# One weight half of each expert subtracted on GpSimd instead of VectorE, in a decoder layer with 32 experts

## The chip, the cores and the metric

The kernel runs on one core of a Trainium2 chip. The metric is the device time of one launch in microseconds; a smaller number is better. The time of a kernel is the median of several launches.

## The reference, cut to what matters

One decoder layer in float32: 1024 tokens of width 1024, an input projection, dilated attention and a pooling mixer, their merge, and then a mixture of experts with 32 experts (4 groups of 8), two for each token. Only the last part bears on the change:

```python
def expert_block(args):
    xb, e = args                       # 128 token rows, their expert
    a = xb @ w_gate[e]                 # 1024 x 512
    bb = xb @ w_up[e]                  # 1024 x 512
    return (jax.nn.silu(a) * bb) @ w_down[e]   # 512 x 1024
```

The rows of an expert's tokens are gathered, run through the block, weighted by their gate and added back into the output.

## The kernel before, in words

The stages ahead of the experts take up to about 790 us of the span. The change lies in the last stage, `route_and_experts` (line 1654), and in the class `ExpertBlocks` (line 1469).

**Products in three passes.** A float32 product is made of three TensorE passes: each operand is split into an upper part (cast to fp32r) and a lower part (the number less its upper part), and upper x upper, lower x upper and upper x lower are accumulated (`three_passes`, line 104). So each weight has to be split on the chip. An expert has three matrices of 2 MB; each is handled in two halves of 1 MB, 128 partitions x 2048 float32. The halves are numbered h = 0 and 1 (gate), 2 and 3 (up), 4 and 5 (down).

**The way of one half.** SyncE loads it from HBM into `raw[h]` (`load`, line 1512), once the lower part of the same half of the expert before is done (`w_lo_done[h]`). ScalarE casts it into `w_hi[h]` (`w_upper`, line 1571), once it has landed and once TensorE has finished with the half of the expert before (`used[h]`). Then the lower part `w_lo[h]` is made from `raw[h]` and `w_hi[h]` by a subtraction, both inputs in SBUF (`w_lower`, line 1576, whose engine is an argument); it waits for `w_hi_done[h]` and counts up `w_lo_done[h]`. TensorE waits for `w_lo_done[h]` ahead of the half's 12 matmuls (`into_hidden`, line 1581; `down`, line 1628). There is one buffer of each kind for each half, so a half is reloaded for the next expert as soon as it is split.

**The order of the work on each engine** is written out by hand, as a `step` for expert i, in which the down product belongs to expert i-1:

- TensorE (line 1986): gate half 0 of i, turn of the hidden rows of i-1, gate half 1, down of i-1 (both halves), turn of the token rows of i+1, up half 0 (h = 2), up half 1 (h = 3).
- ScalarE (line 1784): cast of h = 4 of i-1, upper part of the hidden rows, cast of h = 5, cast of h = 2 of i, silu, cast of h = 3 of i, cast of h = 0 of i+1, copy of y of i-1, upper part of the token rows of i+1 (`x_upper`), cast of h = 1 of i+1.
- VectorE (lines 1917 and 1927): `hidden` of i-1 (line 1606), lower part of h = 4, `h_lower` (line 1625), lower part of h = 5, of h = 2 of i, of h = 3 of i, of h = 0 of i+1, `x_lower` (line 1568) of i+1, lower part of h = 1 of i+1. `hidden`, `h_lower` and `x_lower` have one input in PSUM and one in SBUF.
- GpSimd (line 1733): for each expert i the addition of y into the output (`add_y`, line 1537: a copy of 128 row numbers, a wait for the addition before and for ScalarE's copy of y, an indirect DMA), then the gather of the rows of expert i+4 (`gather`, line 1521: a copy of 128 row numbers and an indirect DMA).
- SyncE (line 1711): loads in the order gate of i, down of i-1, up of i, each behind its own wait, in one queue.

The token rows of i+1 come in before the gate product of i+1: TensorE waits for `x_lo_done` there, and for `hid_done` before it turns the hidden rows.

Of the kernel before, what the change touches and what calls it, by code (L numbers as in the profile page):

```python
# [36 lines left out]
E = NG * NE  # L37
# [1142 lines left out]
def wide(a, n):  # L1180

    return a.unsqueeze(len(a.shape)).to_broadcast([*a.shape, n])
# [471 lines left out]
def route_and_experts(nc, soft, r, w_gate, w_up, w_down, row_idx, gates, over, raw, h2_dram, out):  # L1654
# [7 lines left out]
    with ExitStack() as ctx:  # L1662
# [31 lines left out]
        x = ExpertBlocks(nc, m, soft, w_gate, w_up, w_down, h2_dram, out, row_idx, gate_rows, r.ident, raw, 2,  # L1694
                         psum, r.x1_stored)
        def beyond_main(eng, body):

            eng.wait_ge(count_ready, 1)
            n = eng.value_load(over[0:1, 0:1], min_val=0, max_val=MOST - 1)
            with eng.If(n > 0):  # L1700
                body(n)
# [3 lines left out]
        @block.sync  # L1705
        def _(sp):
            for h in range(raw.EARLY, 6):
                raw.load(sp, 0, h)
            sp.wait_ge(x.gathered[0], 16)

            def further(i):
                x.load(sp, i, i, (0,))
                x.load(sp, i - 1, i - 1, (2,))
                x.load(sp, i, i, (1,))

            x.load(sp, 1, 1, (0, 1))
            with sp.Fori(2, E) as i:
                further(i)
            x.load(sp, E - 1, E - 1, (2,))

            def overflow(n):
                sp.wait_ge(idx_ready, 2)
                with sp.Fori(1, n + 1) as j:
                    expert = sp.value_load(over[0:1, bass.ds(j, 1)], min_val=0, max_val=E - 1)
                    x.load(sp, j + (E - 1), expert, (0, 1, 2))
                stores_due = held_value(sp, n * 16 + 16 * E // 2)
                sp.wait_ge(x.stored[1], 16 * E // 2)
                sp.wait_ge(x.stored[0], stores_due)

            beyond_main(sp, overflow)  # L1730

        @block.gpsimd
        def _(pool):
            def cut_gates():

                link = Chain(pool, cut_chain)
                rest = gates[:].rearrange("p k t -> p (k t)")
                pool.wait_ge(gates_done, 1)
                for n in range(PIECES):
                    link(nc.gpsimd.tensor_copy(gate_piece[:, n], rest))  # L1740
                    if n < PIECES - 1:
                        link(nc.gpsimd.tensor_tensor(rest, rest, gate_piece[:, n], ALU.subtract))
                        link(nc.gpsimd.tensor_scalar(rest, rest, STEP, None, ALU.mult))
                pool.wait_ge(blank_read, 1)
                for n in range(PIECES):
                    nc.gpsimd.tensor_tensor(gate_hot[:, :, :, n * E:(n + 1) * E].rearrange("p k t e -> p (k t) e"),
                                            r.chosen[:].rearrange("p k t e -> p (k t) e"), wide(gate_piece[:, n], E),
                                            ALU.mult).then_inc(gates_cut, 1)

            nc.gpsimd.memset(blank, 0.0).then_inc(blanked, 1)  # L1750
            x.clear_rows(pool)
            for b in range(2):
                pool.wait_ge(r.h2_stored[b], 16 * TT // 2)
            pool.wait_ge(idx_ready, 1)
            x.gather(pool, 0, 0, 0)
            x.gather(pool, 1, 1, 1)
            cut_gates()
            x.gather(pool, 2, 0, 2)
            x.gather(pool, 3, 1, 3)
            x.add_y(pool, 0, 0, 0, 0, (1, 0))  # L1760
            x.gather(pool, 4, 0, 4)
            x.add_y(pool, 1, 1, 0, 1, (0, 1))
            x.gather(pool, 5, 1, 5)
            with pool.Fori(1, E // 2 - 2) as j:
                x.add_y(pool, j * 2, 0, j, j * 2, (1, j))
                x.gather(pool, j * 2 + 4, 0, j * 2 + 4)
                x.add_y(pool, j * 2 + 1, 1, j, j * 2 + 1, (0, j + 1))
                x.gather(pool, j * 2 + 5, 1, j * 2 + 5)
            for i in range(E - 4, E):
                x.add_y(pool, i, i % 2, i // 2, i, (1 - i % 2, (i + 1) // 2))  # L1770
            for b in range(2):
                pool.wait_ge(x.stored[b], 16 * E // 2)

            def overflow(n):
                pool.wait_ge(idx_ready, 2)
                with pool.Fori(1, n + 1) as j:
                    x.gather(pool, j + (E - 1), 0, j + (E - 1))
                    x.add_y(pool, j + (E - 1), 0, j + (E // 2 - 1), j + (E - 1), (0, j + (E // 2 - 1)))

            beyond_main(pool, overflow)  # L1780
# [56 lines left out]
        def _(dve):  # L1837
# [79 lines left out]
            def step(i, first=False, last=False):  # L1917
                if not first:
                    x.hidden(dve, i - 1)
                    x.w_lower(dve, i - 1, 4)  # L1920
                    x.h_lower(dve, i - 1)
                    x.w_lower(dve, i - 1, 5)
                if not first:
                    x.w_lower(dve, i, 2)
                    x.w_lower(dve, i, 3)

            def ahead(i, b):
                x.w_lower(dve, i, 0)
# [7 lines left out]
            for h in range(2, 4):  # L1936
                x.w_lower(dve, 0, h)
            step(0, first=True)
            ahead(1, 1)
            dve.wait_ge(gates_tabled, 1)  # L1940
            join_gates(gate_ps, slice(0, E), E)
            step(1)
            ahead(2, 0)
            step(2)
            ahead(3, 1)
            with dve.Fori(1, E // 2 - 1) as j:
# [162 lines left out]
```

## Time and profile before

| what | us |
|---|---|
| median of 3 runs | 1420.32 |
| lowest and highest of them | 1416.74, 1420.85 |
| the profiled execution | 1427.35 |
| its span, from first to last instruction | 1425.4 |
| granted TensorE clock, mean over the span | 0.977 of full speed |

The profiled execution took 1427.35 us, 2 us more than its span and 7 us more than the median of the runs; durations and starts below are from it. In the rows PE is TensorE, PEld its weight loads, DVE VectorE, ACT ScalarE, POOL GpSimd and SPq the queue of SyncE; L1578 is line 1578 of the kernel.

### The profile page before, as it was taken

Reading aid. Unit: us, or ns where it says so; the run is one execution under the profiler, and the core shown is the slowest. Engines: PE = TensorE matmul, PEld = TensorE weight load, DVE = VectorE, ACT = ScalarE, POOL = GpSimd, SP = SyncE. Lnnn points to the kernel's source line nnn. Section 1 sums busy time; section 2 is a strip of 40 time slices with the busy share of each in tenths; the row PEclk is TensorE's granted clock in tenths of the full one; section 3 lists DMA queues with packets and bytes.
Section 4 is the critical chain, followed back from the end, with each engine's and each line's share of the span. In section 5 each row is a group of like instructions: output and inputs, shape, how many; then the busy total and the mean of one; then the engine's idle time right before and its main releaser. Section 6 shows DMA issues by size and latency. Waiting matters only on the chain. (4 is left out here: it accounts for less than half of the span.)

```text
span 1425.4 us, 18607 instructions
## 1 busy us (share of the span) xinstructions
PE 1355.0 (95%) x6666; PEld 1108.3 (78%) x6666; DVE 835.5 (59%) x956; ACT 732.1 (51%) x821; POOL 329.4 (23%) x171
## 2 busy tenths in 40 slices
PE   8999999999999998999999799999999999999994
PEld 5778888888788887787888578887777787777773
DVE  4401111612256554655346788888888888888883
ACT  5412111222356665212343577777777777777772
POOL 0200000000084000000000523345445444455511
PEclk9999999999989999999999899999999999999997
DMA  5221111221200001343544689999999999999991
GB/s 223 82 103 67 50 53 44 89 97 70 100 18 31 1 0 45 114 147 122 172 169 156 218 316 369 369 370 365 365 355 370 366 373 368 367 356 355 360 329 51
DMA packets 74109, 284.20 MB, mean 199 GB/s; under 512 B 17488, under 2 KB 18896, under 8 KB 49488
## 3 DMA queue, kind: packets, MB, share of 16 engines
q1 hardware_dynamic: 59088, 256.31, 49.2%
q0 software_dynamic: 9216, 16.81, 4.8%
q10 hardware_dynamic: 5760, 10.49, 2.0%
q8 instruction: 28, 0.46, 0.1%
q14 instruction: 17, 0.14, 0.0%
HBM read 264.67 MB, written 35.65 MB: 211 GB/s over the span
## 5 line engine op out<-in xcount | busy, mean ns | idle before, releaser
L1578 DVE TENSOR_TENSOR moe_w_lo<-raw_early,moe_w_hi 128x2048 fp32r<-128x2048 f32 x128 | 292.6, 2295 | 54.1 <-ACT moe_w_hi L1574 54.1
L1574 ACT CAST moe_w_hi<-raw_early 128x2048 fp32r<-128x2048 f32 x128 | 243.5, 1908 | 63.1 <-DMA raw_early<-in_w_exp_gate_dram 41.9
L167 DVE TENSOR_TENSOR w_in_lo<-w_in_raw,w_in_hi 128x1024 f32 (+1 forms) x26 | 31.8, 1225 | 227.9 <-ACT w_in_hi L157 226.6
L1578 DVE TENSOR_TENSOR moe_w_lo<-raw_late,moe_w_hi 128x2048 fp32r<-128x2048 f32 x64 | 146.2, 2285 | 19.7 <-ACT moe_w_hi L1574 19.7
L106 PE MATMUL proj_acc_ps<-w_in_hi,h_hi 128*128 (+1 forms) x384 | 149.7, 390 | 0.0
L108 PE MATMUL proj_acc_ps<-w_in_lo,h_hi 128*128 (+1 forms) x384 | 149.4, 389 | 0.0
L107 PE MATMUL proj_acc_ps<-w_in_hi,h_lo 128*128 (+1 forms) x384 | 149.4, 389 | 0.0
L1574 ACT CAST moe_w_hi<-raw_late 128x2048 fp32r<-128x2048 f32 x64 | 122.3, 1911 | 0.0
L106 PE MATMUL moe_gate_ps<-moe_w_hi,moe_xt_hi 128*128 128x512 f32 x256 | 105.6, 413 | 4.3 <-DVE moe_gate_rows L1855 2.2
L1548 POOL DMA_INDIRECT out_dram<-moe_y,moe_out_row_of x32 | 61.4, 1918 | 206.2 <-ACT moe_y L1645 206.2
L106 PE MATMUL moe_y_ps<-moe_w_hi,moe_ht_hi 128*128 128x512 f32 x256 | 102.3, 400 | 2.1 <-DVE moe_ht_lo L1625 2.1
L106 PE MATMUL moe_up_ps<-moe_w_hi,moe_xt_hi 128*128 128x512 f32 x256 | 103.6, 405 | 0.0
L108 PE MATMUL moe_y_ps<-moe_w_lo,moe_ht_hi 128*128 128x512 f32 x256 | 101.9, 398 | 0.0
L107 PE MATMUL moe_y_ps<-moe_w_hi,moe_ht_lo 128*128 128x512 f32 x256 | 101.9, 398 | 0.0
L108 PE MATMUL moe_gate_ps<-moe_w_lo,moe_xt_hi 128*128 128x512 f32 x256 | 101.7, 397 | 0.0
L107 PE MATMUL moe_gate_ps<-moe_w_hi,moe_xt_lo 128*128 128x512 f32 x256 | 101.4, 396 | 0.0
L108 PE MATMUL moe_up_ps<-moe_w_lo,moe_xt_hi 128*128 128x512 f32 x256 | 101.0, 394 | 0.0
L107 PE MATMUL moe_up_ps<-moe_w_hi,moe_xt_lo 128*128 128x512 f32 x256 | 101.0, 394 | 0.0
L465 ACT ACTIVATE pair_staged<-proj_acc_ps 128x512 f32<-128x512 f32 x32 | 19.1, 598 | 135.1 <-PE proj_acc_ps L108 135.1
L106 PEld LDWEIGHTS proj_acc_ps<-w_in_hi,h_hi 128*128 128x128 f32 x384 | 72.1, 188 | 15.2 <-issue 0.2
L108 PEld LDWEIGHTS proj_acc_ps<-w_in_lo,h_hi 128*128 128x128 f32 x384 | 72.1, 188 | 14.9
L107 PEld LDWEIGHTS proj_acc_ps<-w_in_hi,h_lo 128*128 128x128 f32 x384 | 72.1, 188 | 14.9
(273 smaller groups left out, 2808.0 us busy)
## 6 DMA issues: line engine op xcount, KB each, us to landing
raw_early<-in_w_exp_gate_dram SPq DMA_DIRECT2D x64, 1024.0 KB, 13.4
raw_early<-in_w_exp_up_dram SPq DMA_DIRECT2D x64, 1024.0 KB, 13.3
raw_late<-in_w_exp_down_dram SPq DMA_DIRECT2D x64, 1024.0 KB, 12.0
w_in_raw<-in_w_in_dram SPq DMA_DIRECT2D x30, 512.0 KB, 3.5
merge_gate<-gates_scratch SPq DMA_DIRECT2D x32, 256.0 KB, 3.4
gates_scratch<-pair_staged ACTq DMA_DIRECT2D x24, 256.0 KB, 2.4
norm_x<-in_x_dram SPq DMA_DIRECT2D x8, 512.0 KB, 11.4
out_x<-in_x_dram SPq DMA_DIRECT2D x8, 512.0 KB, 6.0
```

The lines of the kernel that those rows point to most:

```text
L106: nc.tensor.matmul(out, a_hi, b_hi, start=first, stop=False)
L107: nc.tensor.matmul(out, a_lo, b_hi, start=False, stop=False)
L108: return nc.tensor.matmul(out, a_hi, b_lo, start=False, stop=last)
L167: eng.tensor_tensor(self.lo[:, c % 2, q * self.SL:(q + 1) * self.SL, :], self.raw[:, q % 2] if raw is None else raw, self.hi[:, c % 2, q * ...
L465: nc.scalar.activation(staged[:, t % 2, :], acc[t % 4][:], func).then_inc(evacuated, 1)
L1548: pool.indirect_dma_start(out=self.out, out_offset=bass.IndirectOffsetOnAxis(ap=self.out_row_of[b][:, 0:1], axis=0), in_=self.y[:, b, :], ...
L1574: self.nc.scalar.copy(self.w_hi[:, h, :], self.raw[h]).then_inc(self.w_hi_done[h], 1)
L1578: eng.tensor_tensor(self.w_lo[:, h, :], self.raw[h], self.w_hi[:, h, :].bitcast(F32), ALU.subtract).then_inc(self.w_lo_done[h], 1)
```

## The change

GpSimd makes the lower part of half h = 3 (the second half of the up matrix) for experts 1 to 31, ahead of `add_y` of the expert before; VectorE no longer does. For expert 0 VectorE still makes it.

```diff
@@ in the program of GpSimd
             x.gather(pool, 3, 1, 3)
+            x.w_lower(pool, 1, 3)
             x.add_y(pool, 0, 0, 0, 0, (1, 0))
             x.gather(pool, 4, 0, 4)
+            x.w_lower(pool, 2, 3)
             x.add_y(pool, 1, 1, 0, 1, (0, 1))
             x.gather(pool, 5, 1, 5)
             with pool.Fori(1, E // 2 - 2) as j:
+                x.w_lower(pool, j * 2 + 1, 3)
                 x.add_y(pool, j * 2, 0, j, j * 2, (1, j))
                 x.gather(pool, j * 2 + 4, 0, j * 2 + 4)
+                x.w_lower(pool, j * 2 + 2, 3)
                 x.add_y(pool, j * 2 + 1, 1, j, j * 2 + 1, (0, j + 1))
                 x.gather(pool, j * 2 + 5, 1, j * 2 + 5)
             for i in range(E - 4, E):
+                if i < E - 1:
+                    x.w_lower(pool, i + 1, 3)
                 x.add_y(pool, i, i % 2, i // 2, i, (1 - i % 2, (i + 1) // 2))
@@ in the step of VectorE
                 if not first:
                     x.w_lower(dve, i, 2)
-                    x.w_lower(dve, i, 3)
```

## Rows read from the trace of the kernel before

**Rows 1.** Page, the DMA line of the 40 slices of the span.
```profile
DMA  5221111221200001343544689999999999999991
```

**Rows 2.** Windows: stretch, length, PE, PEld, DVE, ACT, POOL busy, PEclk, DMA share, GB/s.
```profile
830.00:840.00 10.00, 10.00 (x49) 8.24 (x48) 10.00 (x6) 9.81 (x8) 3.31 (x2) 1.00 0.81 278
840.00:850.00 10.00, 10.00 (x46) 8.14 (x46) 8.08 (x6) 6.04 (x5) 2.14 (x2) 1.00 0.98 359
1000.00:1100.00 100.00, 97.79 (x444) 77.36 (x443) 85.61 (x48) 75.56 (x55) 48.62 (x22) 1.00 1.01 366
```

**Rows 3.** Timeline of VectorE, x_lower of experts 2, 6, 30 and 31.
```profile
837.14 1.22 DVE L1568 TENSOR_TENSOR moe_xt_lo<-moe_xt_ps,moe_xt_hi 128x1024 fp32r<-128x1024 f32 x1
...
909.37 1.22 DVE L1568 TENSOR_TENSOR moe_xt_lo<-moe_xt_ps,moe_xt_hi 128x1024 fp32r<-128x1024 f32 x1
...
1360.88 1.22 DVE L1568 TENSOR_TENSOR moe_xt_lo<-moe_xt_ps,moe_xt_hi 128x1024 fp32r<-128x1024 f32 x1
...
1379.12 1.22 DVE L1568 TENSOR_TENSOR moe_xt_lo<-moe_xt_ps,moe_xt_hi 128x1024 fp32r<-128x1024 f32 x1
```

**Rows 4.** Timeline of VectorE, one step: h = 1, hidden, then h = 2, 3, 0, x_lower.
```profile
1004.27 2.29 DVE L1578 TENSOR_TENSOR moe_w_lo<-raw_early,moe_w_hi 128x2048 fp32r<-128x2048 f32 x1 [0.28 <-ACT moe_w_hi L1574]
1006.48 1.06 DVE L1606 TENSOR_TENSOR moe_hid<-moe_up_ps,moe_act 128x512 f32<-128x512 f32 x1
...
1012.93 2.28 DVE L1578 TENSOR_TENSOR moe_w_lo<-raw_early,moe_w_hi 128x2048 fp32r<-128x2048 f32 x1
1015.78 2.29 DVE L1578 TENSOR_TENSOR moe_w_lo<-raw_early,moe_w_hi 128x2048 fp32r<-128x2048 f32 x1 [0.57 <-ACT moe_w_hi L1574]
1019.56 2.29 DVE L1578 TENSOR_TENSOR moe_w_lo<-raw_early,moe_w_hi 128x2048 fp32r<-128x2048 f32 x1 [1.48 <-ACT moe_w_hi L1574]
1021.77 1.22 DVE L1568 TENSOR_TENSOR moe_xt_lo<-moe_xt_ps,moe_xt_hi 128x1024 fp32r<-128x1024 f32 x1
```

**Rows 5.** Timeline of ScalarE, the same step: casts of h = 3 and h = 0.
```profile
1013.85 1.90 ACT L1574 CAST moe_w_hi<-raw_early 128x2048 fp32r<-128x2048 f32 x1 [0.87 <-DMA raw_early<-in_w_exp_up_dram]
...
1017.62 1.91 ACT L1574 CAST moe_w_hi<-raw_early 128x2048 fp32r<-128x2048 f32 x1 [1.86 <-DMA raw_early<-in_w_exp_gate_dram]
```

**Rows 6.** DMA view, window 1000 to 1100: loads of the up halves, us to landing.
```profile
raw_early<-in_w_exp_up_dram SPq DMA_DIRECT2D x10, 1024.0 KB, 13.9
```

**Rows 7.** Timelines of GpSimd: a subtraction of 1024 columns, a product of 16.
```profile
42.43 2.36 POOL L167 TENSOR_TENSOR w_in_lo<-w_in_raw,w_in_hi 128x1024 fp32r<-128x1024 f32 x1 [41.21 <-ACT w_in_hi L157]
...
395.47 0.22 POOL L645 TENSOR_TENSOR pooled<-pooled,attn_ratio 128x16 f32<-128x16 f32 x1
```

**Rows 8.** VectorE's line 282, timeline and summary (ns min/median/max).
```profile
42.57 3.30 DVE L282 SCALAR_TENSOR_TENSOR norm_h<-norm_x,norm_rstd,norm_g 128x1024 f32<-128x1024 f32 x1
```
```profile
L282 DVE SCALAR_TENSOR_TENSOR norm_h<-norm_x,norm_rstd,norm_g x8: 1276/1286/3328, 8.4 to 57.2; 128x1024 f32<-128x1024 f32 x8
```

**Rows 9.** Timeline of GpSimd: the copy of row numbers and a gather.
```profile
821.15 0.20 POOL L1542 COPY moe_out_row_of<-row_idx 128x1 uint32<-128x1 uint32 x1
...
1003.79 2.80 POOL L1528 COPY moe_row_of<-row_idx 128x1 uint32 x1
1007.43 3.16 POOL L1533 DMA_INDIRECT moe_rows<-h_scratch,moe_row_of  x1 [0.84 <-POOL moe_row_of L1528]
```

**Rows 10.** Timelines, an early step: ScalarE's casts, VectorE's h = 2, 3, 0; hidden.
```profile
848.53 3.71 ACT L1574 CAST moe_w_hi<-raw_early 128x2048 fp32r<-128x2048 f32 x2
```
```profile
848.59 6.69 DVE L1578 TENSOR_TENSOR moe_w_lo<-raw_early,moe_w_hi 128x2048 fp32r<-128x2048 f32 x3
...
858.83 1.09 DVE L1606 TENSOR_TENSOR moe_hid<-moe_up_ps,moe_act 128x512 f32<-128x512 f32 x1 [0.22 <-PE moe_up_ps L108]
```

**Rows 11.** Timelines, last steps: casts of h = 3 (expert 30), h = 0 (31); h = 0's subtraction.
```profile
1372.47 1.91 ACT L1574 CAST moe_w_hi<-raw_early 128x2048 fp32r<-128x2048 f32 x1 [1.38 <-DMA raw_early<-in_w_exp_up_dram]
1374.97 1.91 ACT L1574 CAST moe_w_hi<-raw_early 128x2048 fp32r<-128x2048 f32 x1 [0.59 <-DMA raw_early<-in_w_exp_gate_dram]
```
```profile
1376.91 2.29 DVE L1578 TENSOR_TENSOR moe_w_lo<-raw_early,moe_w_hi 128x2048 fp32r<-128x2048 f32 x1 [0.21 <-ACT moe_w_hi L1574]
```

## The prediction

> **What bounds the kernel now.** I read the slices of the span first, to find the stage that the change touches. From slice 25 on (each is 35.6 us) the DMA engines are nearly always busy [rows 1]. Windows of ten microseconds show when that begins: between 830 and 840 us their share is 0.81, from 840 us on 0.98, and in the middle of the stage 1.01 at 366 GB/s [rows 2]. TensorE's granted clock is 1.00 in those windows, so no clock effect enters.
>
> Next come the starts of `x_lower`, which mark the beat of the steps [rows 3]. From 837.14 to 909.37 there are 4 intervals, 18.06 us each, while TensorE is busy 10.00 of 10 us: the **early steps** are paced by TensorE. From 909.37 to 1379.12 there are 25 intervals, 18.79 us each; the shortest is the last, 18.24. In these **middle steps** ScalarE's casts wait for DMA, 0.87 us for h = 3 and 1.86 us for h = 0 [rows 5], and every DMA engine is busy: they are paced by the stream of weights. VectorE waits too, 0.57 and 1.48 us, for those casts [rows 4]. A load of an up half lands 13.9 us after its issue [rows 6], where 1 MB at 366 GB/s takes 2.9 us: three to four others are queued ahead, so a load issued 2 us later still lands on time. That is the cushion of the middle steps; early, where the DMA share is below 1, it is thin.
>
> **What is removed.** VectorE loses 31 subtractions of 2.29 us, 71 us in all. In the middle it was waiting anyway, and early TensorE sets the beat. By itself the removal gains nothing.
>
> **What is added: 31 subtractions on GpSimd.** The trace has none of 2048 columns there. A subtraction of 1024 columns with fp32r output takes 2.36 us and an operation of 16 takes 0.22 [rows 7]; the slope is 2.14/1008 us a column, so 2048 take 4.5 to 4.7 us, twice VectorE's time. I take 4.6; plain doubling gives 4.72 as upper end. The Trainium skill, "GPSIMD Engine Reference", section "Elementwise — side-by-side cycle accounting", states 4497 ns for this size; by that the sum below would be 0.1 us a step smaller.
>
> **What the two engines do to each other.** `norm_h` on VectorE, with two inputs in SBUF, takes 1.28 us alone, but 3.30 when it starts at 42.57 beside GpSimd's subtraction [rows 8]. That one ends at 44.79 [rows 7], `norm_h` at 45.87, 1.08 us later: it was held for the whole of it, and saved only 0.20 us of its own start. The other direction shows in the copy of row numbers: 0.20 us alone, 2.80 beside VectorE's h = 1 subtraction, ending at 1006.59, 0.03 us after it [rows 9, 4]. So one holds the other up to its end, in either direction, with 0.2 us of start hidden. The Trainium skill, "SBUF — State Buffer", section "Who interferes with whom", states this rule: a VectorE instruction with two SBUF inputs and a GpSimd instruction that reads SBUF exclude each other for a whole instruction. The trace agrees.
>
> All weight subtractions have two SBUF inputs. What the change really does is put a block of 4.6 us, in which VectorE can't subtract, where a subtraction of 2.3 us was.
>
> **The chain of a step.** In the step at 1004 us, from the start of h = 1 (1004.27) to the start of h = 2 (1012.93) go 8.66 us, through `hidden`, h = 4, `h_lower` and h = 5 back to back but for short waits [rows 4]. Then h = 2 takes 2.28. GpSimd's h = 3 is ready before that ends, where its cast needn't wait for DMA (850.4 against 850.9 in an early step [rows 10]), and begins behind it: 4.6 less the hidden 0.17 is 4.44. VectorE's h = 0 is held and then takes 2.29 - 0.20 = 2.09; `x_lower` ends 1.14 later (1.22 less an overlap of 0.08, as 1004.27 + 2.29 overlaps 1006.48); the next h = 1 starts 0.08 before that. The sum is 8.66 + 2.28 + 4.44 + 2.09 + 1.14 - 0.08 = **18.5 us**. A copy of row numbers may slip in once, 0.2: 18.7 us. That is above the early beat (18.06) and a hair under the middle one (18.79). GpSimd itself isn't full: its gather ends at 1010.59, 5 us before the cast of h = 3 is done [rows 9, 5]; behind the subtraction the row copy and `add_y` move back by some 2 us, which only their spare time pays.
>
> **Terms of the sum.**
> 1. Early steps. In the step at 848 us the cast of h = 3 is done at 850.4, VectorE's h = 2 at 850.9 [rows 10]; GpSimd then works to 855.3, where VectorE's h = 3 ended at 853.1. So the reload of h = 3, and of h = 0 behind it, is issued some 2.3 us later, at a time when the DMA engines are not yet full. `hidden` starts about 1.9 us after its 858.83, and TensorE, with 2.8 us of gate work in hand, stalls about 0.5. Lower end 0, if the thin queue absorbs it; upper end 2.3 + 4 x (18.7 - 18.06) = 4.9, if all the early steps run at the new chain. I take the first shift, **2.3**: after it, demand and DMA rate are about equal.
> 2. Middle steps. Chain 18.7 against 18.79: the stream still sets the mean. Short intervals are cut off: if half of the 25 miss by half of what the shortest does (0.46/2), that is 2.9. Against that, a late step catches up in the next long interval, since the data wait: lower end 0. But the profiled execution was 7.0 us above the median; if all of that lay in the 25 intervals, they are 18.51 in other runs and the chain costs 25 x 0.19 = 4.8. Between 0 and 4.8 I take **2.0**.
> 3. The last step. The cast of h = 3 of expert 30 ends at 1374.38, so GpSimd works to 1379.0. h = 0 of expert 31, ready at 1376.88, is held and ends at 1381.1 instead of 1379.20 [rows 11]. `x_lower` and the last gate product follow, with no DMA wait behind them to absorb it: **1.9**. Lower end 0.5, if the spacing is as in the middle, where the two casts end 3.8 us apart [rows 5]; upper end 2.4.
>
> The sum is 6.2 us: 1433.5 for an execution like the profiled one, 1420.3 + 6.2 = 1426.5 as median. (About 0.3%, 4.3 us, is what a measurement of this kernel can tell from no change.)
>
> **The rivals.**
> - *Absorbed*: the holds fall where VectorE and TensorE wait for DMA anyway, and the cushion carries the early shift as well. For it: the DMA share of 1.01 and the 13.9 us. Against it: the early steps and the last one have no such cover. Only the lower ends remain, 0 to 3.5 us: **1421**. This is the case on the other side, not slower; it decides where the chain of the step stays under the beat of the stream. Chance 0.30.
> - *The chain binds*: VectorE and GpSimd together become the bound. At 4.72 for the block, no start hidden (0.37) and one more copy in between (0.2), a step takes 19.4, 0.6 above the stream: 25 x 0.6 + 4 x 1.3 + 2.4 = 22.6, so 1443; with only the short beat of 18.51 above, 2.3 + 4.8 + 1.9 = 9.0. Centre **1434**. For it: three handovers a step on two engines with little slack. Against it: both hidden starts are in the rows. Chance 0.20.
> - *No hold at this place*: the subtractions overlap freely. Then GpSimd ends h = 3 at 1015.75 + 4.6 = 1020.35 and TensorE, which wants it about then, hardly waits; VectorE is 2 us freer each step. Since TensorE and the stream set the beats, that gives nothing to 2 us less: **1419.5**. Rows 8 speak against it. Chance 0.05, a third of it faster by over 0.3%.
>
> **How the numbers follow.** The forecast (3.5 to 9 us more) has 0.45. Slower by over 0.3%: 0.20 from the binding chain and 0.41 from the forecast, 0.61. Within 0.3%: 0.30 + 0.03 + 0.04, less 0.01 for a dip below in the absorbed case, 0.36. Faster: 0.03. The range goes from 1418, a little under the absorbed case, to 1440, most of the binding chain.
>
> **What the profile after would show.** GpSimd has 31 rows of 4.5 to 4.7 us at line 1578 (longer where held). VectorE has 161 subtractions there; those of h = 0 behind them are longer than 2.29, by 1 us in the middle, up to 2.2 early. `x_lower` starts come 18.6 to 18.8 apart early instead of 18.06, and stay at 18.8 in the middle; the DMA share there stays at 1.0; the waits of casts for DMA shrink but don't vanish. It would be wrong if VectorE's rows stay at 2.29 beside GpSimd's (no hold), if the middle intervals rise above 19 with a DMA share under 0.98 (binding chain), or if the early intervals stay at 18.06.

## The result, and the profile after

| | before | after |
|---|---|---|
| median of 20 runs each, us | 1420.03 | 1423.83 |
| lowest and highest | 1415.93, 1427.96 | 1419.07, 1433.88 |
| the profiled execution | 1427.35 | 1423.5 |

The ratio is 1.0031, with an interval of 1.0016 to 1.0047: the change costs 4.4 us (2.3 to 6.7). The forecast was 6.2 us more.

The two profiled executions don't compare by their spans. `x_lower` of expert 1 starts at 816.81 us before and at 808.64 after: the stages ahead, which the change doesn't touch, differ by 8.2 us. So both are measured from marks inside the stage. Below are TensorE's first gate matmuls of experts 2, 6, 10, 18 and 31 (start, us), called gate marks from here on, of the kernel before:

```profile
840.53 0.39 PE L106 MATMUL moe_gate_ps<-moe_w_hi,moe_xt_hi 128*128 128x512 f32 x1
...
912.78 0.39 PE L106 MATMUL moe_gate_ps<-moe_w_hi,moe_xt_hi 128*128 128x512 f32 x1
...
985.24 0.39 PE L106 MATMUL moe_gate_ps<-moe_w_hi,moe_xt_hi 128*128 128x512 f32 x1
...
1136.49 0.50 PE L106 MATMUL moe_gate_ps<-moe_w_hi,moe_xt_hi 128*128 128x512 f32 x1 [0.36 <-DVE moe_xt_lo L1568]
...
1381.01 0.39 PE L106 MATMUL moe_gate_ps<-moe_w_hi,moe_xt_hi 128*128 128x512 f32 x1
```

and of the kernel after:

```profile
832.50 0.50 PE L106 MATMUL moe_gate_ps<-moe_w_hi,moe_xt_hi 128*128 128x512 f32 x1
...
906.99 0.50 PE L106 MATMUL moe_gate_ps<-moe_w_hi,moe_xt_hi 128*128 128x512 f32 x1
...
981.44 0.50 PE L106 MATMUL moe_gate_ps<-moe_w_hi,moe_xt_hi 128*128 128x512 f32 x1
...
1130.58 0.50 PE L106 MATMUL moe_gate_ps<-moe_w_hi,moe_xt_hi 128*128 128x512 f32 x1
...
1376.81 0.50 PE L106 MATMUL moe_gate_ps<-moe_w_hi,moe_xt_hi 128*128 128x512 f32 x1 [0.20 <-DVE moe_xt_lo L1568]
```

| stretch, by these marks | before | after | more |
|---|---|---|---|
| `x_lower` of expert 1 to gate of expert 2 | 23.72 | 23.86 | 0.14 |
| gate of 2 to gate of 6, 4 steps | 72.25 (18.06 each) | 74.49 (18.62) | 2.24 |
| gate of 6 to gate of 31, 25 steps | 468.23 (18.73) | 469.82 (18.79) | 1.59 |
| of these: 6 to 10, 4 steps | 72.46 (18.12) | 74.45 (18.61) | 1.99 |
| of these: 10 to 18, 8 steps | 151.25 (18.91) | 149.14 (18.64) | -2.11 |
| of these: 18 to 31, 13 steps | 244.52 (18.81) | 246.23 (18.94) | 1.71 |
| gate of 31 to the end of the span | 44.39 | 44.39 | 0 |

The sum (without the three rows "of these") is 3.97 us, close to the measured 4.4. The boundary at expert 6 is the prediction's, and it hides something: in the kernel before the short steps of 18.05 go on to expert 9, and in the kernel after the mean step is 18.6 all the way from expert 2 to expert 18. So 4.2 us are lost by expert 10; up to expert 18 half of that comes back, as the even 18.64 is below the 18.91 of the kernel before; and from there on 1.7 us are lost again. These are single profiles, and parts of a microsecond say little.

The page of the kernel after shows who does the work now: 31 subtractions on GpSimd, 97 + 64 = 161 on VectorE (columns: busy us, mean ns, idle ahead of them).

```profile
L1578 DVE TENSOR_TENSOR moe_w_lo<-raw_early,moe_w_hi 128x2048 fp32r<-128x2048 f32 x97 | 264.8, 2732 | 94.6 <-ACT moe_w_hi L1574 94.6
...
L1578 POOL TENSOR_TENSOR moe_w_lo<-raw_early,moe_w_hi 128x2048 fp32r<-128x2048 f32 x31 | 147.0, 4741 | 162.2 <-ACT moe_w_hi L1574 162.2
...
L1578 DVE TENSOR_TENSOR moe_w_lo<-raw_late,moe_w_hi 128x2048 fp32r<-128x2048 f32 x64 | 146.2, 2284 | 15.4 <-ACT moe_w_hi L1574 15.4
```

The mean of the 97 is 2732 ns, that of the 64 is 2284: the first group holds the subtractions that GpSimd's block holds up. An early step shows it, VectorE first, then GpSimd (timelines of after):

```profile
841.00 2.29 DVE L1578 TENSOR_TENSOR moe_w_lo<-raw_early,moe_w_hi 128x2048 fp32r<-128x2048 f32 x1
844.69 5.22 DVE L1578 TENSOR_TENSOR moe_w_lo<-raw_early,moe_w_hi 128x2048 fp32r<-128x2048 f32 x1 [1.40 <-ACT moe_w_hi L1574]
849.84 1.21 DVE L1568 TENSOR_TENSOR moe_xt_lo<-moe_xt_ps,moe_xt_hi 128x1024 fp32r<-128x1024 f32 x1
850.97 2.27 DVE L1578 TENSOR_TENSOR moe_w_lo<-raw_early,moe_w_hi 128x2048 fp32r<-128x2048 f32 x1
853.17 1.08 DVE L1606 TENSOR_TENSOR moe_hid<-moe_up_ps,moe_act 128x512 f32<-128x512 f32 x1
...
857.43 2.29 DVE L1578 TENSOR_TENSOR moe_w_lo<-raw_late,moe_w_hi 128x2048 fp32r<-128x2048 f32 x1 [0.47 <-ACT moe_w_hi L1574]
...
1371.89 3.73 DVE L1578 TENSOR_TENSOR moe_w_lo<-raw_early,moe_w_hi 128x2048 fp32r<-128x2048 f32 x1 [3.16 <-ACT moe_w_hi L1574]
```
```profile
842.94 4.82 POOL L1578 TENSOR_TENSOR moe_w_lo<-raw_early,moe_w_hi 128x2048 fp32r<-128x2048 f32 x1 [7.37 <-ACT moe_w_hi L1574]
...
1368.86 4.62 POOL L1578 TENSOR_TENSOR moe_w_lo<-raw_early,moe_w_hi 128x2048 fp32r<-128x2048 f32 x1 [9.58 <-ACT moe_w_hi L1574]
```

GpSimd's block starts at 842.94 while VectorE's h = 2 runs to 843.29, is held until then, and ends at 847.76, 4.47 us after it. VectorE's h = 0 starts at 844.69, is held to 847.76 and ends at 849.91, 2.15 us later: a row of 5.22 us instead of 2.29. The block at 1368.86, which nothing holds, takes 4.62 us. The middle of the stage (windows: PE, PEld, DVE, ACT, POOL busy, PEclk, DMA share, GB/s; before: [rows 2]):

```profile
1000.00:1100.00 100.00, 99.16 (x451) 78.35 (x451) 81.55 (x46) 73.35 (x54) 68.68 (x28) 1.00 1.00 367
```

GpSimd is busy 20 us more of the 100, the stream moves as much as before, and TensorE's granted clock is 1.00 in both. It is 1.00 in each step from expert 2 on, too, so the clock has no part in the cost.

### The profile page after: what moved, and what is told of

Read it like the earlier page. It is cut to its first block and busy times, and to the rows that moved or that the text cites. A ratio compares the mean times of both kernels' runs of the same rounds, so it can differ in the third digit from the quotient of the medians.

```text
span 1421.2 us, 18607 instructions
## 1 busy us (share of the span) xinstructions
PE 1352.2 (95%) x6666; PEld 1095.9 (77%) x6666; DVE 802.3 (56%) x925; ACT 731.8 (51%) x821; POOL 449.8 (32%) x202
## 5 line engine op out<-in xcount | busy, mean ns | idle before, releaser
L1578 DVE TENSOR_TENSOR moe_w_lo<-raw_early,moe_w_hi 128x2048 fp32r<-128x2048 f32 x97 | 264.8, 2732 | 94.6 <-ACT moe_w_hi L1574 94.6
L1578 POOL TENSOR_TENSOR moe_w_lo<-raw_early,moe_w_hi 128x2048 fp32r<-128x2048 f32 x31 | 147.0, 4741 | 162.2 <-ACT moe_w_hi L1574 162.2
L1578 DVE TENSOR_TENSOR moe_w_lo<-raw_late,moe_w_hi 128x2048 fp32r<-128x2048 f32 x64 | 146.2, 2284 | 15.4 <-ACT moe_w_hi L1574 15.4
L1533 POOL DMA_INDIRECT moe_rows<-h_scratch,moe_row_of x26 | 82.5, 3174 | 21.6 <-POOL moe_row_of L1528 21.6
```

The lines of the kernel that those rows point to most:

```text
L1533: pool.indirect_dma_start(out=self.rows[:, b, :], out_offset=None, in_=self.h2_dram, in_offset=bass.IndirectOffsetOnAxis(ap=rows_of, axis= ...
L1578: eng.tensor_tensor(self.w_lo[:, h, :], self.raw[h], self.w_hi[:, h, :].bitcast(F32), ALU.subtract).then_inc(self.w_lo_done[h], 1)
```

## The experiments

Ratios are to the kernel before, on the same chip, with 95% intervals. "Early" is the mean step between TensorE's gate marks of experts 2 and 6, "middle" that between 6 and 31, "stage" the time from the gate of expert 1 to the end of the span, all in us and from one profile each. One profile says less than a ratio: e8 at 1.0007 has a stage 1.5 us shorter than before, so differences of stage under 2 us carry little by themselves.

| kernel | median | median of before beside it | ratio | early | middle | stage |
|---|---|---|---|---|---|---|
| before | | | 1 | 18.06 | 18.73 | 604.52 |
| after | 1423.83 | 1420.03 | 1.0031 [1.0016, 1.0047] | 18.62 | 18.79 | 608.50 |
| e1_fill | 1428.23 | 1420.18 | 1.0056 [1.0035, 1.0077] | 18.06 | 18.96 | 611.43 |
| e2_early_only | 1423.39 | 1420.18 | 1.0017 [0.9997, 1.0038] | 18.62 | 18.74 | 606.41 |
| e3_late_only | 1424.11 | 1420.18 | 1.0027 [1.0011, 1.0043] | 18.06 | 18.79 | 606.24 |
| e5_half | 1419.89 | 1420.18 | 1.0002 [0.9984, 1.0021] | 18.06 | 18.68 | 602.37 |
| e4_two | 1570.83 | 1421.3 | 1.1066 [1.1031, 1.1102] | 23.66 | 23.48 | 752.96 |
| e6_pieces | 1577.82 | 1421.3 | 1.1127 [1.1079, 1.1176] | 23.81 | 23.84 | 762.22 |
| e7_reload | 1416.21 | 1420.84 | 0.9974 [0.9951, 0.9998] | 18.06 | 18.67 | 601.87 |
| e8_fill_short | 1420.91 | 1420.84 | 1.0007 [0.9988, 1.0025] | 18.06 | 18.69 | 603.03 |
| e9_fill_many | 1418.16 | 1421.1 | 0.9975 [0.9955, 0.9994] | 18.06 | 18.58 | 598.33 |
| e10_after_hid | 1421.41 | 1421.1 | 0.9999 [0.9980, 1.0019] | 18.44 | 18.77 | 606.52 |
| e11_before_hid | 1415.43 | 1421.1 | 0.9966 [0.9947, 0.9986] | 18.45 | 18.55 | 599.58 |
| e12_hid_reload | 1412.94 | 1421.1 | 0.9942 [0.9921, 0.9963] | 18.44 | 18.55 | 599.24 |

**Early and middle apart.** e2 gives GpSimd the subtraction for experts 1 to 6 alone, e3 for 7 to 31 alone.

```diff
e2, GpSimd, against the kernel after (VectorE's loop split in the same way)
-            with pool.Fori(1, E // 2 - 2) as j:
+            with pool.Fori(1, 3) as j:
                 x.w_lower(pool, j * 2 + 1, 3)
...
+            with pool.Fori(3, E // 2 - 2) as j:
+                x.add_y(pool, j * 2, 0, j, j * 2, (1, j))
...
e3: the other way round
```

> GpSimd subtracts h = 3 of experts 1 to 6 alone, VectorE from expert 7 on. Theory (all of the cost arises before the stream of weights fills the DMA engines): the first interval 22.6, the next four 18.62, later ones 18.8 on average; ratio 1.002 to 1.004, all of the loss. Rival (the cost comes evenly, or in the last steps): 6 of 31 of 4 us, ratio 1.001 or less.

> The other part: VectorE subtracts h = 3 of experts 1 to 6, GpSimd of experts 7 to 31. Theory: early intervals 18.06 as in the kernel before; from expert 7 on h = 0 is held by 1 to 3 us in every step, but the chain (18.62) stays under the stream (18.79), so nothing is lost: ratio 0.999 to 1.001. Rival (cost spread over the steps): 25 of 31 of it, ratio 1.0025. If the last step pays as the prediction had it, 1.9 us, ratio 1.0013.

By the profiles e2 costs 1.9 us of the stage, e3 1.7 and the whole change 4.0: the parts add up, nearly. The early steps of e2 are 18.62, its middle ones 18.74, as before; in e3 it is the reverse. By the medians e2's interval still holds no change, and e3's excludes it, so the theory that all of the cost arises early missed: e3 was to lose nothing. In e3 one can see why `x_lower` is a poor clock: where GpSimd begins, `x_lower` steps by 20.15 us,

```profile
922.40 1.22 DVE L1568 TENSOR_TENSOR moe_xt_lo<-moe_xt_ps,moe_xt_hi 128x1024 fp32r<-128x1024 f32 x1
942.55 1.21 DVE L1568 TENSOR_TENSOR moe_xt_lo<-moe_xt_ps,moe_xt_hi 128x1024 fp32r<-128x1024 f32 x1
```

while TensorE, between its gate marks of the same two experts, goes on by 18.17:

```profile
925.65 0.39 PE L106 MATMUL moe_gate_ps<-moe_w_hi,moe_xt_hi 128*128 128x512 f32 x1
...
943.82 0.50 PE L106 MATMUL moe_gate_ps<-moe_w_hi,moe_xt_hi 128*128 128x512 f32 x1
```

The 2 us are the lead that `x_lower` had on TensorE, and no time of the kernel. Only what comes after the lead is used up counts.

**Half the block.** In e5 GpSimd subtracts columns 1024 to 2047 of h = 3 and VectorE the others.

```diff
+            x.w_lower_part(pool, 1, 3, 1024, 2048)
@@ VectorE's step
                     x.w_lower(dve, i, 2)
+                    x.w_lower_part(dve, i, 3, 0, 1024)
```

> GpSimd subtracts columns 1024 to 2047 of h = 3, VectorE columns 0 to 1023. Theory (the block in which the two exclude each other goes into the chain of the step): 2.4 less 0.2 on GpSimd and 1.2 less 0.1 on VectorE make 3.3 to 3.6 us in place of 4.6, the chain is 17.5 to 17.8, under TensorE's 18.06: early intervals back at 18.06, ratio 0.999 to 1.0015. Rival (the loss goes with GpSimd's share of columns): half of 4 us, ratio 1.0015, and early intervals of 18.3.

The two halves (line 1583) exclude each other; timelines of e5:

```profile
847.30 2.28 DVE L1578 TENSOR_TENSOR moe_w_lo<-raw_early,moe_w_hi 128x2048 fp32r<-128x2048 f32 x1
849.50 3.42 DVE L1583 TENSOR_TENSOR moe_w_lo<-raw_early,moe_w_hi 128x1024 fp32r<-128x1024 f32 x1
852.84 2.28 DVE L1578 TENSOR_TENSOR moe_w_lo<-raw_early,moe_w_hi 128x2048 fp32r<-128x2048 f32 x1
```
```profile
849.24 2.60 POOL L1583 TENSOR_TENSOR moe_w_lo<-raw_early,moe_w_hi 128x1024 fp32r<-128x1024 f32 x1 [7.89 <-ACT moe_w_hi L1574]
```

VectorE's half took 3.42 us here, and its h = 0 behind it an undisturbed 2.28. From the end of h = 2 to the end of h = 0 go 5.5 us (849.58 to 855.12), where the kernel after takes 6.6 (843.29 to 849.91), and the early step stays at 18.06, where the rival wanted 18.3. So in the early steps the cost goes with the length of the chain. The ratio by itself doesn't decide: its interval, up to 1.0021, still holds half the cost.

**GpSimd busy, but free of the hold.** In e1 GpSimd subtracts 16 columns of h = 3 and fills the rest with zeros; the lower part of that half is left out. Fills read nothing. e8 and e9 fill in float32, in one instruction and in 28.

```diff
e1
+    def w_fill(self, eng, i, h):
+        eng.wait_ge(self.w_hi_done[h], i + 1)
+        eng.tensor_tensor(self.w_lo[:, h, 0:16], self.raw[h][:, 0:16], self.w_hi[:, h, 0:16].bitcast(F32), ALU.subtract)
+        eng.memset(self.w_lo[:, h, 16:1536].bitcast(F16), 0.0)
+        eng.memset(self.w_lo[:, h, 1536:2048].bitcast(U8), 0.0).then_inc(self.w_lo_done[h], 1)
e8
+        eng.memset(self.w_lo[:, h, 16:2048].bitcast(F32), 0.0).then_inc(self.w_lo_done[h], 1)
e9
+        cuts = [16 + 2032 * n // 28 for n in range(29)]
+        for c0, c1 in zip(cuts, cuts[1:]):
+            last = eng.memset(self.w_lo[:, h, c0:c1].bitcast(F32), 0.0)
```

> GpSimd subtracts only 16 of the 2048 columns of h = 3 (experts 1 to 31) and fills the others with zeros by two fills that read nothing from SBUF, so the lower part of these columns is left out. w_lo_done of h = 3 still comes some 4.5 to 5.3 us after its start, so TensorE's wait, the reload and GpSimd's queue are as in the changed kernel; only the SBUF reads beside VectorE are gone. Theory (mutual hold): VectorE's subtractions of h = 0 are back at about 2.3 us, the four early intervals of x_lower at 18.06 and the first one near 20.3; the time is that of the kernel before, ratio 0.999 to 1.0015. Rival (GpSimd is slow and its result, or the work queued behind it, late): early intervals stay at 18.6 and the ratio at 1.003. A ratio between, with intervals at 18.06, would mean that the later reload has a share of its own.

> As the run with fills, but one float32 fill of 2032 columns (about 1.8 us), so that w_lo_done of h = 3 comes about as early as in the kernel before; the lower part of these columns is left out again. If the fills cost through their lateness (TensorE waits for them 0.5 us a step, reload 2.4 us late), this is the time of the kernel before, ratio 0.998 to 1.001, and the middle mean is back at 18.8. If GpSimd's writes as such slow the stream of weights, the middle mean stays near 18.9 and the ratio at 1.003 or more.

> As the run with one short float32 fill, but the same 2032 columns are filled in 28 float32 pieces of 72 or 73 columns, about 0.16 us each, so that w_lo_done of h = 3 is as late as in the first run with fills (4.3 to 5 us) while only float32 is written and no more of it than in the short one; the lower part of these columns is left out. If the first run's loss comes from lateness (TensorE waits for the fill, reload late and no hold), the ratio is 1.004 to 1.007 and the middle mean 18.9. If it comes from the 16-bit and 8-bit fills as such, 0.999 to 1.002.

In e1 VectorE's h = 0 runs beside the fills in its plain 2.29 us (VectorE, then GpSimd):

```profile
847.71 2.29 DVE L1579 TENSOR_TENSOR moe_w_lo<-raw_early,moe_w_hi 128x2048 fp32r<-128x2048 f32 x1 [1.40 <-ACT moe_w_hi L1575]
```
```profile
845.96 0.43 POOL L1584 TENSOR_TENSOR moe_w_lo<-raw_early,moe_w_hi 128x16 fp32r<-128x16 f32 x1 [5.60 <-ACT moe_w_hi L1575]
846.33 2.63 POOL L1585 MEMSET moe_w_lo<- 128x3040 f16 x1
848.90 1.80 POOL L1586 MEMSET moe_w_lo<- 128x2048 uint8 x1
```

The early steps are back at 18.06, with `w_lo[3]` nearly as late as in the kernel after: 14.7 to 15.2 us behind the gate mark against 15.1 to 15.3. So their 0.56 us a step is the hold's, and not the late `w_lo[3]`'s. The reload of h = 0 is not as late in e1 (15.6 us behind the mark of expert 2; after 17.6, before 14.9), but no load is waited for there in the kernel after: from 828 to 963 us, up to the step of expert 9, the longest wait for a weight load is 0.3 us, once. The middle steps of e1 went up to 18.96, though, which no theory expected: between 905 and 1365 us TensorE's weight loads, which run beside its matmuls, wait 12.2 us for `w_lo[3]`, 22 times (3.0 us and 8 times after), and its matmuls stand still 3.8 us for it, 12 times (after: not at all). With the shorter fills of e8 (1.79 us) nothing is lost, and e9 is even 0.25% faster (interval 0.9955 to 0.9994), with VectorE relieved and nothing held. e9's 28 fills were to take as long as e1's, and took 2.68 us together, so it doesn't tell whether e1's loss comes from its 16 and 8 bit fills or from ending 2 us later than e9's. That stays open.

**Two blocks, and one block in pieces.** In e4 GpSimd has h = 2 as well; in e6 h = 3 in four instructions of 512 columns.

```diff
e4, GpSimd
+            x.w_lower(pool, 1, 2)
             x.w_lower(pool, 1, 3)
e6
+        for c in range(4):
+            cols = slice(c * 512, (c + 1) * 512)
+            last = eng.tensor_tensor(self.w_lo[:, h, cols], self.raw[h][:, cols], self.w_hi[:, h, cols].bitcast(F32),
+                                     ALU.subtract)
+        last.then_inc(self.w_lo_done[h], 1)
```

> GpSimd subtracts h = 2 and h = 3 of experts 1 to 31, VectorE four halves. VectorE's own work falls by another 2.2 us a step. Theory: what counts is the chain, VectorE's h = 5, then GpSimd's two blocks of 4.6 to 4.8 one after the other, then the held h = 0; it is 2.7 us longer than the 18.62 of the changed kernel, 21.3, above the stream's 18.79 in every step: all intervals of x_lower 21.2 to 21.5, DMA share near 0.88, time 1420 + 25 x 2.5 + 4 x 3.2 + 5 = 1500, ratio 1.05 to 1.06. Rival (no chain; VectorE is relieved and the DMA stream still sets the beat): ratio under 1.01. Rival (no hold, TensorE waits for GpSimd's results): some 1 to 2 us a step, ratio 1.02 to 1.04, with h = 0 on VectorE at 2.3 us.

> GpSimd subtracts h = 3 as before this edit, but in four instructions of 512 columns (1.25 to 1.35 us each) in place of one of 2048. Theory (the hold lasts as long as one instruction, and the engine that waits gets in at its end): VectorE's h = 0 is held by at most 1.3 us, so its rows are 2.1 to 3.5 us and none 5.2; GpSimd's pieces behind it are held in turn by 2.2 us, so w_lo of h = 3 is ready 2 to 4 us later and TensorE's up product waits for it: early intervals 18.3 to 20, ratio 1.003 to 1.02. Rival (the hold lasts until GpSimd's queue has nothing to read): h = 0 rows stay up to 5.2 us and intervals about 18.7 to 19.

Both lose over 10%, far more than either expectation had, and e6 with the very work of the kernel after. GpSimd and VectorE in e6, one middle step:

```profile
1012.15 9.35 POOL L1585 TENSOR_TENSOR moe_w_lo<-raw_early,moe_w_hi 128x512 fp32r<-128x512 f32 x4 [9.79 <-ACT moe_w_hi L1574]
```
```profile
1013.89 3.15 DVE L1578 TENSOR_TENSOR moe_w_lo<-raw_early,moe_w_hi 128x2048 fp32r<-128x2048 f32 x1 [1.40 <-ACT moe_w_hi L1574]
...
1018.10 2.28 DVE L1578 TENSOR_TENSOR moe_w_lo<-raw_early,moe_w_hi 128x2048 fp32r<-128x2048 f32 x1
...
1026.26 1.09 DVE L1614 TENSOR_TENSOR moe_hid<-moe_up_ps,moe_act 128x512 f32<-128x512 f32 x1 [5.88 <-issue]
```

The four pieces last 9.35 us, where the whole took 4.6 to 4.8: the hold ends with an instruction, and VectorE's waiting subtraction goes in ahead of GpSimd's next piece. h = 0 is held 0.9 us only, but the pieces wait for h = 0 and again for h = 1. `w_lo[3]` is done at 1021.5, TensorE stands still for it, and VectorE's `hidden` waits for TensorE's up product. The step is 23.84, and the loss 157 us in all. e4 loses in the same way: between its two blocks VectorE's h = 0 goes in, they last 11.46 us instead of about 9.1, and most steps are 23.5 to 23.7. I had the two back to back and so expected some 80 us; it became 150.

```profile
1012.69 11.46 POOL L1578 TENSOR_TENSOR moe_w_lo<-raw_early,moe_w_hi 128x2048 fp32r<-128x2048 f32 x2 [3.52 <-ACT moe_w_hi L1574]
```

Part of both losses is TensorE's clock, and this part the kernel after doesn't have. In e6 TensorE stands still for `w_lo[3]`, and behind that its matmuls start 0.43 us apart instead of 0.23 (timeline; then windows as above). Over the 4 us behind the stand the granted clock is 0.57 of full speed, and from 1023 to 1025 it is 0.50, the lower of its two levels (1.2 GHz); from 1025.5 on it is 1.00 again:

```profile
1021.55 0.57 PE L106 MATMUL moe_up_ps<-moe_w_hi,moe_xt_hi 128*128 128x512 f32 x1 [3.99 <-POOL moe_w_lo L1585]
1021.92 0.63 PE L107 MATMUL moe_up_ps<-moe_w_hi,moe_xt_lo 128*128 128x512 f32 x1
1022.35 0.63 PE L108 MATMUL moe_up_ps<-moe_w_lo,moe_xt_hi 128*128 128x512 f32 x1
```
```profile
1021.50:1025.50 4.00, 3.95 (x10) 3.13 (x11) 0.00 (x0) 0.00 (x0) 2.28 (x4) 0.57 0.73 240
1025.50:1037.00 11.50, 11.50 (x53) 9.34 (x52) 8.39 (x5) 7.57 (x6) 1.72 (x2) 1.00 0.97 341
```

The half's 12 matmuls take 4.45 us (1021.55 to 1026.00) instead of 2.8, and `hidden` waits for them, so by estimate 1.6 us of each step, some 50 of the 157, are the clock's. e4 shows it in its steps: three of the 29 from expert 2 on kept a granted clock of 0.98 or 0.99 and took 22.4 to 22.6 us, the others had 0.93 or 0.94 and took 23.5 to 23.7. Here is one of each:

```profile
1004.73:1027.10 22.37, 18.81 (x86) 14.94 (x84) 15.77 (x7) 13.90 (x10) 17.25 (x6) 0.99 0.82 285
1027.10:1050.73 23.63, 20.08 (x85) 15.87 (x84) 15.76 (x7) 13.90 (x10) 19.46 (x8) 0.93 0.87 316
```

**The late reload alone.** e7 is the kernel before, with the reload of h = 3 (and all behind it in SyncE's queue) held back until VectorE has done h = 0. For expert 2 it is issued 14.9 us behind the gate mark, about as late as in the kernel after (15.3; before 12.6). The reload of h = 0 behind it is late by less: 15.8, where the kernel after has 17.6 and the kernel before 14.9.

```diff
     def load(self, sp, i, expert, mats):
+        next_due = held_value(sp, i + 1) if 1 in mats else None
         for h in [2 * w + j for w in mats for j in range(2)]:
             wait(sp, self.w_lo_done[h], i)
+            if h == 3:
+                sp.wait_ge(self.w_lo_done[0], next_due)
             self.held.load(sp, expert, h)
```

> The kernel before, with VectorE subtracting all halves; only the reload of h = 3 waits, beside its own subtraction, for that of h = 0 of the next expert, and is so issued 2.2 us later in early steps and up to 3.8 us in the middle. It is the later reload of the changed kernel alone, with no GpSimd work and no hold. Theory (the loads queued ahead cover it but for the thin start): early intervals 18.06, middle mean 18.8, ratio 0.999 to 1.002; landing of up halves 2 to 3 us sooner after issue than 13.9. Rival (the lateness of reloads is what slows the stream, in the changed kernel and in the run with fills): ratio 1.003 to 1.006.

It cost nothing; the kernel became 0.26% faster, which is barely told from no change (the interval ends at 0.9998), and which wasn't expected. The early steps are 18.06. The DMA view, from 950 to 1370 us, shows the wait in the queue shorter, 10.9 us from issue to landing (before 14.0, after 12.1), and the window the stream at 368 GB/s with a share of 0.97 (before 366 at 1.01):

```profile
raw_early<-in_w_exp_up_dram SPq DMA_DIRECT2D x45, 1024.0 KB, 10.9
```
```profile
1000.00:1100.00 100.00, 98.04 (x454) 78.46 (x453) 85.64 (x48) 75.07 (x54) 46.02 (x21) 1.00 0.97 368
```

**What the step of 18.62 consists of.** After the change `x_lower` comes just in time for TensorE, and `hidden` stands behind h = 1: it ends at 854.25 (853.17 + 1.08), and TensorE's turn of the hidden rows starts right then (timeline of after):

```profile
853.91 0.39 PE L108 MATMUL moe_gate_ps<-moe_w_lo,moe_xt_hi 128*128 128x512 f32 x1
854.30 0.66 PE L1615 MATMUL moe_ht_ps<-route_ident,moe_hid 128*128 128x128 f32 x4
```

Behind the turn come ScalarE's upper part of the hidden rows and its cast of h = 5, for which VectorE waits 0.47 us at 857.43 (above). e10 (kernel after) and e11 (kernel before) put `hidden` ahead of h = 1; e12 is e11 with e7's wait.

```diff
                     x.hidden(dve, i - 1)
+                    x.w_lower(dve, i, 1)
                     x.w_lower(dve, i - 1, 4)
...
             def ahead(i, b):
                 x.w_lower(dve, i, 0)
                 x.x_lower(dve, i, b)
-                x.w_lower(dve, i, 1)
```

> The changed kernel, but VectorE does hidden of expert i-1 ahead of the lower part of h = 1 instead of behind it. Theory (the 18.62 of the early steps is the loop x_lower, h = 1, hidden, turn on TensorE, cast, h = 5, h = 2, GpSimd's block, h = 0, x_lower; hidden sits 2.2 us late in it): TensorE's turn no longer waits, VectorE's wait of 0.46 us at h = 5 goes, early intervals fall from 18.62 to 18.05 to 18.25 although h = 0 is still held (rows up to 5.2 us). Time as the kernel before or a little under: ratio 0.997 to 1.001. Rival (the held h = 0 by itself sets the beat, whatever the order): early intervals stay at 18.6, ratio 1.003.

> The same swap in the kernel before. Early intervals stay at 18.06, since TensorE is full there and x_lower 2 us ahead; TensorE's waits for hidden in the middle (24.6 us in all between 905 and 1375) go. If the stream of weights sets the middle beat, the mean stays at 18.75 to 18.8 and the ratio is 0.998 to 1.001; if that wait was part of the beat, the mean falls to 18.5 and the ratio to 0.994 to 0.997.

> The swap and the later reload of h = 3 together, in the kernel before. The later reload alone ran at 0.9974 with a middle mean of 18.64, near the 18.62 that a step takes when hidden sits behind h = 1. If that order was what held it there, the mean falls to 18.3 to 18.5 and the ratio to 0.990 to 0.995; if the stream holds it, 0.996 to 0.998.

e10 is level with the kernel before (0.9999), though h = 0 is held as long as ever, and `hidden` waits a little for the up product instead:

```profile
861.54 5.25 DVE L1578 TENSOR_TENSOR moe_w_lo<-raw_early,moe_w_hi 128x2048 fp32r<-128x2048 f32 x1 [1.37 <-ACT moe_w_hi L1574]
866.72 1.21 DVE L1568 TENSOR_TENSOR moe_xt_lo<-moe_xt_ps,moe_xt_hi 128x1024 fp32r<-128x1024 f32 x1
868.22 1.09 DVE L1606 TENSOR_TENSOR moe_hid<-moe_up_ps,moe_act 128x512 f32<-128x512 f32 x1 [0.29 <-issue]
```

The early step fell only to 18.44, where 18.05 to 18.25 was expected. The swap is worth as much without the change: e11 is at 0.9966, its middle steps at 18.55 instead of 18.73 and its early ones at 18.45, where 18.06 was expected: h = 1 is now late, and TensorE's weight loads wait for it (4.8 us, 13 times, between 830 and 1060 us). Whether that or the hold sets e10's 18.44 isn't told apart. So in the kernel before TensorE's wait for `hidden` was part of the middle beat. The swap gains 0.3% with GpSimd's block and without it, and so it doesn't remove the cost of the change: e10 over e11 is 0.9999/0.9966 = 1.0033, as after over before. Only the place differs: with the swap in both, the early steps are equal (18.44 and 18.45) and the middle ones 18.77 against 18.55. e10 and e11 stay within 0.3 us of each other up to the gate of expert 13 and are 5.6 us apart at that of expert 31. Why the hold costs nothing early there and more later was not followed further. e12 is the fastest kernel here: 1412.94, ratio 0.9942, with the stream at 371 GB/s in this window:

```profile
1000.00:1100.00 100.00, 99.27 (x459) 79.88 (x458) 87.73 (x50) 75.33 (x55) 21.61 (x21) 1.00 0.99 371
```

## Why the prediction was right or wrong

**Right, with its numbers.** The hold (block to 4.47 us after h = 2, forecast 4.44; held h = 0 to 2.15 us behind it, forecast 2.09; unheld block 4.62, forecast 4.6), the 161 and 31 subtractions, the early steps at 18.6 to 18.8 and the DMA share of 1.0 in the middle. The forecast chain of 18.5 to 18.7 was met by 18.62. VectorE's rows of h = 0 became longer, as forecast, but early by 2.9 us (5.22), where up to 2.2 was forecast, and in the middle by 0.5 to 2.1 (2.75 to 4.39), where it was 1. The rule of the Trainium skill, "SBUF — State Buffer", section "Who interferes with whom", by which such a pair excludes each other for a whole instruction, agrees with this: 5.22 instead of 2.29 us in the kernel after, and 2.29 beside the fills of e1. The sign was right, and the total of 6.2 us stands against 4.4 (2.3 to 6.7).

**The step that failed: the reason given for term 1.** Its 2.3 us were to be a single shift, the late reload of h = 3 and h = 0 while the DMA engines aren't full. TensorE lost 2.24 + 0.14 us there, the same size, but by another way: four steps at the new chain, 4 x 0.56. That was the alternative the prediction had kept for its upper end (4 x 0.64). e7 makes the reload of h = 3 late and loses nothing; e1 has the late `w_lo[3]` without the hold and keeps 18.06; e2 has the early steps at 18.62; and in the kernel after no cast waits over 0.3 us for a load up to 963 us, so that the later reload of h = 0 cost nothing there either. The agreement in size is chance. It also rests on where the early steps are said to end: the short steps of the kernel before went on to expert 9, and by expert 10 the chain had cost 4.2 us.

**Terms 2 and 3 were too large**: 3.9 us together, 1.6 measured. The last step (1.9) cost nothing behind the gate of expert 31, 44.39 us in both. The prediction took the end of `x_lower` for the clock, which is late by 1.4 us of hold; but it had 0.67 us of lead there (1379.12 + 1.22 against TensorE's 1381.01), TensorE's own place lies in the 25 steps, and what reached it is within their 1.6. The 1.6 us of the middle are near the 2.0 taken, but they are not an even 0.06 us a step: 1.99 us were lost up to expert 10, 2.11 came back up to expert 18, and 1.71 were lost behind it. The first part is short steps cut off, as the term had it: 18.05 to 18.29 became 18.6. What costs the last part was not tested by itself. e3, with the middle and the end alone, costs 1.7 in its profile.

**"The stream sets the middle beat" was incomplete.** e9, e11 and e12 have middle steps of 18.55 to 18.58 with the same bytes. TensorE's wait for `hidden` was part of the 18.73, and so perhaps, by e7's 0.26%, was the way SyncE's queue was filled. The cushion of the queue, 13.9 us [rows 6], held, and early too, where the prediction called it thin.

**The rivals.** *Absorbed* (1421) held for the last step, not for the early ones. *The chain binds* was true up to expert 18, at 18.6 a step and not at its 19.4, and not behind it; e4 and e6 show what a longer chain costs. *No hold* fell.

## What to carry to other kernels

Before an operation moves to another engine, ask which operations of the two engines exclude each other, and add up the chain of both through the handovers. Here VectorE was relieved of 71 us of work and the step got longer (18.06 to 18.62 early). A mark that runs ahead of the bottleneck overstates a loss by its lead, so take the marks on the engine that sets the beat. And try the order on the busy engine before the engine: putting the operation that TensorE turns next ahead of one that has time gave 0.3%, where the move cost 0.3%.

## What the runs showed of the hardware

- Cutting an operation that VectorE's subtractions exclude made it lose its place: four instructions of 512 columns took 9.35 us where one of 2048 takes 4.62, and the kernel lost 11%, about a third of it, by estimate, through TensorE's clock. VectorE's waiting subtraction went in between the pieces.
- Behind a stand of 3.99 us in e6 TensorE's granted clock was 0.57 for 4 us, and its matmuls started 0.43 us apart instead of 0.23. Behind stands of 3.4 us in e4 it fell in most steps (0.93 over the step), but behind the one before 1024.20 it stayed at 1.00.
- Loads issued later, into a shorter queue (10.9 against 14.0 us from issue to landing), came at a slightly higher rate (368 against 366 GB/s in one window) and a ratio of 0.9974 (0.9951 to 0.9998). Why the rate is higher wasn't settled.
- Fills of 72 float32 columns on GpSimd took 0.096 us each (28 in 2.68), one of 2032 columns 1.79. A kernel with a float16 and a uint8 fill of 2.63 and 1.80 us ran at 1.0056 of the kernel before, though nothing was held; which property of these fills costs that is open.
